# Token and gated-output transposes moved from TensorE to DMA, modulation in place on VectorE

## The diff under test

The items "T" and "turn" leave the list of fills, hold no PSUM bank and have weight 0. ScalarE issues a DMA transpose for each of them: from `xn` straight to `hT`, one per tile, and from `oab` straight to `oT`, one per tile. A new kind of item "M" modulates `hT` in place on VectorE, 8 instructions per block, each over one group of 128 channels and all tokens of the block. In a block the order becomes: the transposes of the tokens ahead of the first queries, then the outputs of the block before, then "M" among the later queries. Waits follow: the first "NS" of a block, which overwrites `xn`, waits for the transposes of the block before; "P" waits for the four transposes of `oab`; GpSimd waits for the transpose of one tile before it writes the next into `oab`.

```diff
--- before.py
+++ after.py
@@ -66,8 +66,13 @@
 def kv_items(k, n_tb):
 
     nt = 4 if 0 <= k < n_tb else 2
-    return ([("T", k, j) for j in range(4)], [("KA", k, mc) for mc in range(4)] + [("KB", k), ("VB", k)]
+    return ([("T", k, t) for t in range(nt)], [("KA", k, mc) for mc in range(4)] + [("KB", k), ("VB", k)]
             + [("VA", k, t) for t in range(nt)])
+
+
+def mod_items(k):
+
+    return [("M", k, j) for j in range(4)]
 
 
 def q_items(k):
@@ -86,7 +91,7 @@
 
 
 def weight(item):
-    return {"P": 0.5, "T": 0.35, "turn": 0.35}.get(item[0], 1.0)
+    return {"P": 0.5, "T": 0.0, "M": 0.0, "turn": 0.0}.get(item[0], 1.0)
 
 
 def work_order(n_tb):
@@ -95,19 +100,18 @@
     order = [("X", 0, 0), ("X", 0, 1)]
     for t in range(4):
         order += [("NS", 0, t), ("NC", 0, t), ("X", 0, t + 2) if t < 2 else ("X", 1, t - 2)]
-    order += [("A", c) for c in range(8)] + [("TS",), ("AT",)]
     tr, kv = kv_items(0, n_tb)
-    order += tr
+    order += [("A", c) for c in range(8)] + tr + [("TS",), ("AT",)] + mod_items(0)
     for t in range(4):
         order += [("NS", 1, t), kv[t], ("NC", 1, t), ("X", 1, t + 2) if t < 2 else ("X", -1, t - 2)]
     order += kv[4:6]
     tr, kv1 = kv_items(1, n_tb)
-    order += tr
+    order += tr + mod_items(1)
     for t in range(2):
         order += [("NS", -1, t), kv1[2 * t], ("NC", -1, t), kv1[2 * t + 1], ("X", 2, t)]
     order += kv1[4:6]
     tr, kv2 = kv_items(-1, n_tb)
-    order += tr + kv2[0:6]
+    order += tr + mod_items(-1) + kv2[0:6]
     for o, va in enumerate(kv[6:] + kv1[6:] + kv2[6:]):
         order.append(va)
         if o < 7:
@@ -135,11 +139,14 @@
         ys = out_items(k - 1) if k > 0 else []
         if k == 0:
             fills += [("AG", 0), ("AG", 1)] + qs[0:4] + [("AG", 2), ("AG", 3)]
+            fills += tr
         else:
-            fills += qs[0:4]
+            fills += tr + qs[0:4]
+        md = mod_items(k + 2) if nt2[k] else []
+        fills += ys
         for j in range(4):
-            fills += tr[j:j + 1] + ys[2 * j:2 * j + 2]
-        fills += qs[4:8] + kv
+            fills += md[j:j + 1] + qs[4 + j:5 + j]
+        fills += kv
         norms = {}
         for t in range(nt2[k]):
             norms.setdefault(1 + 3 * t, []).append(("NS", k + 2, t))
...
@@ -362,6 +371,13 @@
     def x_index(k, t):
         return {-1: 8, 0: 0, 1: 4}.get(k, 4 * k + 2) + t
 
+    blocks = sorted(range(-1, n_tb + 1), key=place)
+
+    def turned(e, k):
+
+        p = place(k)
+        e.wait_ge(d_hT[p % 2], 16 * sum(len(tiles(b)) for b in blocks[p % 2:p + 1:2]))
+
     def wview(j):
         w = U_W[units[j][0]]
         return wbuf[:, j % NW, 0:8 * w].rearrange("p (a b) -> p a b", b=w)
@@ -451,27 +463,6 @@
             for kc in range(8):
                 m = e.matmul(bank[0:8, 0:256], lhsT=siluT[:, kc, :], rhs=w[:, kc * 256:(kc + 1) * 256],
                              start=(kc == 0), stop=(kc == 7))
-            m.then_inc(s_fill, 1)
-
-        def transposes(item):
-            _, k, j = item
-            nt = len(tiles(k))
-            e.wait_ge(s_xn, x_index(k, nt - 1) + 1)
-            bank = bank_of(item)[:, :].bitcast(BF16)
-            for kc2 in range(2):
-                kc = 2 * j + kc2
-                for t in range(nt):
-                    m = e.transpose(out=bank[:, kc2 * 512 + t * 128:kc2 * 512 + (t + 1) * 128],
-                                    in_=xn[:, t, kc * 128:(kc + 1) * 128], identity=idb[:])
-            m.then_inc(s_fill, 1)
-
-        def turn(item):
-            _, k, t = item
-            e.wait_ge(s_oab, 4 * (4 * k + t) + 4)
-            bank = bank_of(item)[:, :].bitcast(BF16)
-            for j in range(8):
-                m = e.transpose(out=bank[:, j * 128:(j + 1) * 128],
-                                in_=oab[:, j // 4, (j % 4) * 128:(j % 4 + 1) * 128], identity=idb[:])
             m.then_inc(s_fill, 1)
 
         def scores(k, t, kind, jo):
...
@@ -535,12 +526,9 @@
                                  rhs=cs[0:8, 0, 0:8], start=True, stop=True)
                 m.then_inc(s_fill, 1)
                 e.wait_ge(s_idb, 1)
-            elif what == "T":
-                transposes(item)
             elif what == "KA":
                 if item[2] == 0:
-                    e.wait_ge(s_hTa, 4 * (place(k) + 1))
-                    e.wait_ge(s_hTv, 4 * (place(k) + 1))
+                    e.wait_ge(s_hT, 8 * (place(k) + 1))
                 features(item, unit_of_work(item), item[2] * 128, hT[:, k % 3], 128 * len(tiles(k)))
             elif what == "KB":
                 features(item, unit_of_work(item), 0, hT[:, k % 3], 128 * len(tiles(k)))
@@ -561,7 +549,8 @@
             elif what == "P":
                 _, _, fc, pi = item
                 if fc == 0 and pi == 0:
-                    e.wait_ge(s_oT, 4 * (k + 1))
+                    for t in range(4):
+                        e.wait_ge(d_oT[t], 16 * (k + 1))
                 ws = unit_of_work(item)
                 bank = bank_of(item)
                 for c in range(4):
@@ -603,6 +590,8 @@
                 t = item[2]
                 n = x_index(k, t)
                 e.wait_ge(d_x[n % 2], 16 * (n // 2 + 1))
+                if t == 0 and place(k) > 0:
+                    turned(e, blocks[place(k) - 1])
                 e.activation(out=xn[:, t, :], in_=xs[:, n % 2, :], func=AF.Square,
                              accum_out=small[:, SM_SSQ + t:SM_SSQ + t + 1]).then_inc(s_ssq, 1)
             elif what == "NC":
@@ -612,18 +601,13 @@
                 e.activation(out=xn[:, t, :], in_=xs[:, n % 2, :], func=AF.Copy,
                              scale=small[:, SM_RSTD + t:SM_RSTD + t + 1]).then_inc(s_xn, 1)
             elif what == "T":
-                j = item[2]
-                nt, s = len(tiles(k)), seq_of(k)
-                if k == 0 and j == 0:
-                    e.wait_ge(s_mod, 2)
-                if j % 2 == 0:
-                    bank = filled(item)[:, :].bitcast(BF16)
-                    for kc in (2 * j, 2 * j + 1):
-                        c = (kc - 2 * j) * 512
-                        e.activation(out=hT[:, k % 3, kc, 0:nt * 128], in_=bank[:, c:c + nt * 128], func=AF.Identity,
-                                     scale=mod[:, 0, kc, s:s + 1], bias=mod[:, 1, kc, s:s + 1]).then_inc(s_hTa, 1)
-                else:
-                    e.wait_ge(s_fill, C.fill[item] + 1)
+                t = item[2]
+                last = ("A", 7) if k < 2 else ("VA", -1, 1) if k == 2 else ("G", k - 3, 7, 1)
+                if t == 0:
+                    e.wait_ge(s_fill, C.fill[last] + 1)
+                e.wait_ge(s_xn, x_index(k, t) + 1)
+                e.dma_start_transpose(out=hT[:, k % 3, :, t * 128:(t + 1) * 128],
+                                      in_=xn[:, t, :]).then_inc(d_hT[place(k) % 2], 16)
             elif what == "QA":
                 bank = filled(item)
                 e.mul(out=QA[:, k % 2, item[2], :], in_=bank[:, :], mul=0.125).then_inc(s_QA, 1)
@@ -663,6 +647,17 @@
                 if n >= NPT:
                     e.wait_ge(s_pv, n - NPT + 1)
                 e.activation(out=PT[:, n % NPT, :], in_=S[:, :], func=AF.Exp).then_inc(s_exp, 1)
+            elif what == "turn":
+                t = item[2]
+                if t == 0 and k >= 2:
+                    e.wait_ge(s_fill, C.fill["P", k - 2, 7, 1] + 1)
+                    e.wait_ge(s_ssy, 8 * (k - 1))
+                if t == 0 and k < 2:
+                    e.wait_ge(s_texp, 24 + 7)
+                    e.wait_ge(s_fill, C.fill["AG", 3] + 1 if k else 1)
+                e.wait_ge(s_oab, 4 * (4 * k + t) + 4)
+                e.dma_start_transpose(out=oT[:, k % 2, :, t * 128:(t + 1) * 128],
+                                      in_=oab[:].rearrange("p a b -> p (a b)")).then_inc(d_oT[t], 16)
             elif what == "TS":
                 for o in range(3):
                     for h in range(8):
@@ -825,11 +820,6 @@
                 e.wait_ge(d_xr[xi], 16 * (i // NXR + 1))
                 e.scalar_tensor_tensor(out=xr[:, xi, :], in0=t1[:], scalar=rstd, in1=xr[:, xi, :], op0=ALU.mult,
                                        op1=ALU.add).then_inc(s_xo, 1)
-            elif what == "turn":
-                t = item[2]
-                bank = filled(item)[:, :].bitcast(BF16)
-                e.tensor_copy(out=oT[:, k % 2, :, t * 128:(t + 1) * 128],
-                              in_=bank.rearrange("p (a b) -> p a b", b=128)).then_inc(s_oT, 1)
             elif what == "qk":
                 weigh(*item[1:])
             elif what == "fin":
@@ -857,16 +847,14 @@
                 if k == 3:
                     e.wait_ge(s_ggrow, 4)
                     e.tensor_tensor(out=gate_row, in0=gate_row, in1=gate_g, op=ALU.mult).then_inc(s_ggrow, 1)
-            elif what == "T":
-                j = item[2]
+            elif what == "M":
                 nt, s = len(tiles(k)), seq_of(k)
-                if j % 2:
-                    bank = filled(item)[:, :].bitcast(BF16)
```

(27 more changed lines are left out.)

## The computation

```python
shift, scale, gate = split(silu(c) @ w_ada + b_ada, 3)           # one row per sequence
h = rms_norm(x, g_pre) * (1 + scale) + shift
proj = h @ w_in                                                  # 1024 -> 5376
qa, ka, va, za, qb, kb, vb, zb, ga, gb = cut(proj)
oa = neighbourhood_attention(qa, ka, va, na_rpb) * silu(za)      # 8 heads of 64
ob = sliding_window_attention(qb, kb, vb, sink) * silu(zb)       # 8 heads, 2 key heads
merged = sigmoid(ga) * (oa @ w_pa) + sigmoid(gb) * (ob @ w_pb)
y = x + gate * rms_norm(merged @ w_out, g_post)
```

## Baseline

| | |
|---|---|
| time, median of 3 (range) | 2763.96 us (2759.39 to 2842.42) |
| profiled execution, its own time | 2755.62 us |
| span shown, slowest of 8 cores | 2754.1 us (cores 2730.4 to 2754.1) |
| granted TensorE clock, mean of that core | 0.984 of full |
| TensorE matmul busy | 2617.9 us, 95% |
| VectorE busy | 1438.3 us, 52% |
| ScalarE busy | 1408.8 us, 51% |
| GpSimd busy | 676.0 us, 25% |
| chain that ended last | TensorE 82%, DMA 9%, issue 3%, VectorE 2% |
| bytes moved by DMA | 470.79 MB, mean 171 GB/s |

### Profiler output for the unedited kernel

The page is one execution under the profiler, slowest core; times in us unless marked ns, Lnnn a source line. Parts: engine busy times, 40 slices in busy tenths (PEclk is TensorE's granted clock), DMA queues, the critical chain, the costliest instruction groups (busy, mean ns, idle before and its releaser), DMA issues.

```text
span 2754.1 us, 60365 instructions; the slowest of 8 cores (2730.4 to 2754.1 us)
## 1 busy us (share of the span) xinstructions
PE 2617.9 (95%) x20400; PEld 1277.6 (46%) x20400; DVE 1438.3 (52%) x2499; ACT 1408.8 (51%) x2094; POOL 676.0 (25%) x992
## 2 busy tenths in 40 slices
PE   6789799999999999999999999999999899999977
PEld 3444344444444454445444444444444444444433
DVE  1355355565645555555555565555555555556553
ACT  3455355554555545455555545554555455555532
POOL 1012222231322222222223232222222222313222
PEclk9999899999999999999999999999999999999989
DMA  9665954554555454445454544555454545444444
GB/s 276 166 181 142 217 190 158 188 167 157 182 163 196 154 187 158 159 158 185 165 180 170 175 167 161 182 161 190 154 180 156 164 161 181 159 172 152 156 138 134
DMA packets 91349, 470.79 MB, mean 171 GB/s; under 512 B 10776, under 2 KB 10904, under 8 KB 68016
## 3 DMA queue, kind: packets, MB, share of 16 engines
q1 hardware_dynamic: 53472, 323.79, 35.0%
q0 software_dynamic: 25488, 99.10, 12.9%
q10 hardware_dynamic: 12096, 44.05, 4.9%
HBM read 424.92 MB, written 57.18 MB: 175 GB/s over the span
## 4 chain that ended last, share of the span: by engine, by line
PE 82%; DMA 9%; issue 3%; DVE 2%; POOL 1%; ACT 1%; SPq 0%; DVEq 0%; POOLq 0%; ACTq 0%
PE MM L443 34%; PE MM L435 21%; PE MM L568 10%; DMA y<-xr 5%; PE OB L518 5%; PE S L493 4%; DMA wbuf<-wu 2%; PE S L498 2%; PE MM L452 2%; PE MM L473 1%; PE MM L554 1%; DVE xr L826 1%; PE MM L464 1%; DMA hT<-w_ada 1%; ACT PT L665 1%
## 5 line engine op out<-in xcount | busy, mean ns | idle before, releaser
L443 PE MATMUL MM<-hT,wbuf 128*128 128x512 bf16 (+1 forms) x4720 | 1117.0, 381 | 19.1 <-DMA wbuf<-wu 14.3
L665 ACT ACTIVATE PT<-S 128x1024 bf16<-128x1024 f32 x650 | 664.2, 1022 | 291.1 <-PE S L498 148.8
L443 PEld LDWEIGHTS MM<-hT,wbuf 128*128 128x128 bf16 x4720 | 424.5, 98 | 490.4 <-issue 55.0
L648 ACT ACTIVATE th<-MM 128x512 f32<-128x512 f32 x480 | 286.2, 596 | 503.4 <-PE MM L443 372.9
L706 DVE TENSOR_TENSOR PT<-PT,TN 128x1024 bf16<-128x1024 bf16 x350 | 280.1, 801 | 397.0 <-ACT PT L665 394.7
L435 PE MATMUL MM<-wbuf,hT 128*128 128x512 bf16 x1952 | 462.8, 381 | 5.6 <-DMA wbuf<-wu 4.1
L933 POOL TENSOR_TENSOR mT<-m 128x512 bf16<-128x512 f32 x160 | 213.2, 1332 | 567.1 <-DVE m L807 566.0
L929 POOL TENSOR_TENSOR oab<-otmp,sz 128x256 bf16<-128x256 f32 x320 | 220.0, 708 | 442.1 <-DVE otmp L733 441.6
L706 DVE TENSOR_TENSOR PT<-PT,TS 128x1024 bf16<-128x1024 bf16 x230 | 183.7, 799 | 255.8 <-ACT PT L665 255.5
L568 PE MATMUL MM<-oT,wbuf 128*128 128x512 bf16 x1280 | 315.3, 380 | 0.0
L435 PE MATMUL MM<-wbuf,mT 128*128 128x512 bf16 x1280 | 306.0, 383 | 9.8 <-POOL mT L933 5.8
(11 more groups left out here) (81 smaller groups left out, 1941.7 us busy)
## 6 DMA issues: line engine op xcount, KB each, us to landing
wbuf<-win_bf SPq DMA_DIRECT2D x152, 1024.0 KB, 5.5
wbuf<-win_bf SPq DMA_DIRECT2D x152, 768.0 KB, 5.0
xs<-xe ACTq DMA_DIRECT2D x84, 512.0 KB, 4.7
xr<-xe POOLq DMA_DIRECT2D x80, 512.0 KB, 5.4
y<-xr POOLq DMA_DIRECT2D x80, 512.0 KB, 6.1
wbuf<-win_bf SPq DMA_DIRECT2D x19, 512.0 KB, 6.9
wbuf<-wu POOLq DMA_DIRECT2D x8, 1024.0 KB, 13.6
win_bf<-wbuf SPq DMA_DIRECT2D x8, 1024.0 KB, 10.1
```

What stands on the lines that cost most here:

```text
L443: m = e.matmul(bank[:, 0:ntok], lhsT=ws[:, kc, c0:c0 + 128], rhs=src[:, kc, 0:ntok], start=(kc == 0), stop=(kc == 7))
L648: e.activation(out=th[:, i % 2, :], in_=bank[:, :], func=AF.Tanh, scale=0.5).then_inc(s_th, 1)
L665: e.activation(out=PT[:, n % NPT, :], in_=S[:, :], func=AF.Exp).then_inc(s_exp, 1)
```

## Timing with the edit

Change in run time: +6.6%.

The changed kernel is slower: 1.0659 times the time before, 95% interval 1.0627 to 1.0691. The median is 2941.36 us (lowest 2933.65) beside 2761.68 us for the kernel before.

A forecast was written before the change was run, and what follows sets the result against it. The prediction took TensorE to bound the kernel between the start and the last block. Its sum was 2764 - 104 (transposes removed) + 20 (given back) = 2680 us, between 2635 and 2880 us.

The forecast's parts named there:

- the transposes' work, 104 us of TensorE, would go: On TensorE, the bound: removing token transposes (54.6 us) and gated-output transposes (49.4 us) takes 104.0 us off the end.
- I give back 20 us for the start, the tail, and ScalarE's issue time ahead of some exponentials: Allowance of 20 us added back to the time for start, tail and ScalarE's issuing of the transposing transfers.
- At that rate one would take about 2.4 us, and even at half the rate about 5 us: Landing of one 256 KB transposing transfer, at the rate of a plain 512 KB load in 4.7 us; they mostly fit.
- The strongest way to be slower: DMA engines: transposes at a quarter of plain rate, weights late, about 2970 us; slower by over 2% had chance 0.26.

## Review

### Why the prediction was wrong

The prediction was 2680 us, faster by 3%; the kernel takes 1.0659 times the time before. The main cause: ScalarE, which computes the exponentials that TensorE's next scores wait for, is held while it issues the DMA transposes. With the same transposes issued by SyncE the kernel took 2808.6 instead of 2941.4 us, and the time per block fell from 133.5 to 127.6 us.

- **That the transposes' work, 104 us of TensorE, would go was right.** TensorE ran 19088 matmuls instead of 20400. Worked out from the stretch from 600 to 2600 us of the slowest core (its busy time over 2000, times its time per block), TensorE was busy for 126.4 us of a block before (of 128.4). With SyncE as issuer it was 123.7 us (of 128.6), a part of them at half clock, where the removal of 104 us is some 5 us per block.
- **The failed step is "I give back 20 us for the start, the tail, and ScalarE's issue time ahead of some exponentials".** I reckoned with the landing of a transfer and hardly with its issue: moving the issue to another engine alone gave back 133 us, several times the whole term. One issue takes ScalarE's queue 1.23 us at least, and ScalarE's next instruction starts only behind it. Four stand in a row in each block; in the block at 1221 us they took 8.22 us, and ScalarE's idle time ahead of the first query behind them was 7 to 12 us in each block between 550 and 2600 us. An exponential is due every 4 us or so, so TensorE's scores waited 2.8 to 8.5 us in each of these blocks. With the four set apart by two items of matmuls each and ScalarE still the issuer, one issue took 1.25 us in the median and the time per block fell to 129.6 us; with the gated outputs alone transposed by DMA, one issue at a time, the kernel took 0.9933 times the time before (2740 and 2742 us).
- **A gap costs more than its length.** After a wait of 3.47 us TensorE ran at half clock: eight matmuls took 3.33 us instead of 1.89, at a granted clock of 0.56. Over the whole stretch from 600 to 2600 us the granted clock is 0.97 where it was 1.00. Of one block of the changed kernel, of 133.8 us on the slowest core, 125.6 us are busy and 8.2 idle, where before it was 126.4 and 2.0: most of the work that was removed was given back inside the busy time, and the waits came on top.
- **"At that rate one would take about 2.4 us, and even at half the rate about 5 us" was near for undisturbed transposes and wrong for the start.** At best the transposes landed in 3.1 us; in the changed kernel those of the tokens took 6.9 us in the median from 500 us on, and TensorE hardly waited for them (2.7 us in all for the modulation behind them, from 600 to 2600 us). The Trainium skill, Advanced Engine Details and Errata, section X-Bar Transpose (TRN2), says that "TRN2 transpose DMAs are as fast as regular DMAs"; with SyncE as issuer the trace bears that out roughly from 500 us on (256 KB landed in 3.3 us in the median, a plain load of 512 KB in 4.7 us). In the start it doesn't hold: from 360 us on, beside weight loads that convert from float32, four transposes landed after 12 to 65 us, and ScalarE was held for 61.8 us by three issues. The start as a whole brought TensorE to the projections of the fourth block at 440 instead of 380 us in the mean of the cores (471 on the slowest). With the token transposes of the first five blocks and the gated outputs of the first one back on TensorE (and SyncE as issuer of the rest) it was there at 378 us. With the issue on SyncE and the start cured so, the kernel took some 2756 us (its outputs spread a little, too); the 76 us that are still missing to 2680 are the third piece below and what stays open.
- **The strongest way to be slower was named with nearly the right time, 2970 us, and the wrong mechanism.** It had transposes at a quarter of the plain rate taking 56% more of the DMA engines' time, so that weights come late. Between 600 and 2600 us the share of the DMA engines rose only from 0.51 to 0.61, the weights landed in 5.5 us as before, and TensorE did not wait for them. That the number was near is luck.
- **A third piece was not thought of: the new order.** With the transposes gone from between the outputs, the eight output items of a block take 16.6 us from first to last instead of 18.4. GpSimd, which waits for a store of y (some 6 us to landing) before it loads the next rows, then falls behind, and VectorE and TensorE after it. With SyncE issuing, this is TensorE's largest wait, 71.9 us from 600 to 2600 us on the slowest core where the kernel before has 24.7 us; by my estimate from these two that is 3 us of idle time per block, to which the half clock behind each wait adds. With the tokens back on TensorE, between the outputs, these take 18.3 us and the wait is 22.0 us. Setting the outputs apart (about 29 us) took it down to 3.3 us, but in an order that made weights late, at 2863.7 us in all; a milder spread by weights (about 17 us) left 51.8 us of it and made TensorE wait 13.5 us for the modulation in place. So the chain is shown in the trace, its removal is shown, and what it is worth in time stays open. With SyncE as issuer, the start cured and that milder spread, the kernel is level with the one before (0.9988): no version here had the whole 104 us.

The Trainium skill, VectorE: DVE Perf Modes, section Rules for kernel authors, advises TensorE for a 128 x 128 transpose if PSUM is an acceptable destination and the DMA crossbar otherwise. The outcome of the whole change agrees (1.0659), that of the gated outputs alone does not (0.9933): there the DMA transpose won some 18 us, with TensorE the bound and, as its 2.1 us of waits for an exponential show, little held up behind the issue.

### What to carry to other kernels

Price a DMA by what its issue takes from the engine that issues it, not only by its bytes and its landing: on an engine that feeds the bottleneck, four issues in a row are one long instruction (here 8 us). Put them on an engine with nothing urgent behind them, or apart, and keep them away from phases in which other heavy transfers run. And look at what removed work did besides: here the transposes were also the spacing that kept a chain of stores off the path.

### What the runs showed of the hardware that was not expected

- A DMA transpose of 128 x 1024 bfloat16 takes the issuing queue 1.23 us at least, on ScalarE and on SyncE alike, and 1.25 to 1.28 us in the median where it was not held up. Issued in a row by ScalarE, with weight loads from SyncE in flight, the third took up to 4.5 and the fourth up to 7.2 us; in SyncE's own queue, where four also stand in a row, none took over 2.2 us from 500 us on.
- Beside converting weight loads a transpose can hold its issuer for 31.6 us and land after 64.7 us, with the engines counted as full and 88 GB/s moved. The packets of 256 bytes into which the transposes are cut took 29 ns on average from 600 to 2600 us (18 in the median) and 420 ns on average from 370 to 420 us (31 in the median: about a third of them took over 500 ns). What in the DMA engines does that was not tried.
- Modulating `hT` in place (SBUF to SBUF, bfloat16) took 413 ns for 128 x 512, beside 533 ns out of PSUM, both on VectorE.
